# Scores of a hybrid attention kernel, issued two heads at a time in the two halves of the TensorE array

## The chip, the cores and the metric

The kernel runs on one core of one Trainium2 chip. The metric is the device time of one execution in microseconds, input and output included. A lower time is better.

## The reference, cut to what matters

Two layers of a streaming encoder, over 1024 prompt tokens and 32 sample tokens that also read a cache of 1024 keys. All of it is float32.

```python
# group A: 8 query heads, 2 kv heads, head size 64; the keys are picked per query by an indexer of 4 heads
dots  = einsum('bqhd,bld->bqhl', iq, ik_all)
score = einsum('bqh,bqhl->bql', iw, relu(dots)) * IDX_SCALE
score = where(admissible, score, -inf)           # chunk-causal, chunks of 64
_, idx = lax.top_k(score, topk)                  # 256 keys for each query
s = einsum('bqngd,bqknd->bngqk', qg, k_sel) * 64 ** -0.5
o = einsum('...', softmax(s), v_sel)
# group B: 4 heads over a window of 128 keys, with sinks; group M: 4 heads over 256 memory tokens
# x = x + (concat(A, B, M) * silu(gate)) @ w_out
```

## The kernel before

The queries are cut into tiles t = 0 to 7 of 128 rows and a tile 8 of 32 rows (the sample, SMP). A loop over the two layers holds one program for each engine, and every engine walks the same list STEPS in order, doing its own part of each step. The order of that list is therefore the order of each engine's queue, and semaphores tie the engines together.

The first part of a layer makes the keys. In the step KEYS t, TensorE projects a tile. NORM transposes a later tile, KEYS_T transposes the rotated keys, and CACHE transposes rows of the cache. Between these lie the steps INDEX: TensorE multiplies the queries of one indexer head by all keys of the tile into one PSUM buffer of 1024 columns, ScalarE takes the relu times a weight, and VectorE adds it into `bias`. A top-k by bisection follows (COUNT, on VectorE and ScalarE) beside the projections QUERIES and GATE on TensorE.

The second part is attention. The items of a tile are B, A0, M, A1 (A0 is kv group 0 with its four query heads, A1 is kv group 1). The scores of item i + 2 are made while item i is transposed and multiplied by its values:

- QK i, j: TensorE writes the scores of head j (for B and M, of all four heads) to a buffer `score_ps0` or `score_ps1`, which take turns (SCORE_USE). VectorE reads them with the bias added and keeps the row maximum (L1210), and that frees the buffer; ScalarE takes the exponential (L970). For M, VectorE only takes the maximum, and ScalarE reads the scores from PSUM (L983) and frees the buffer.
- SCALE: VectorE divides by the sum.
- PT i, g: TensorE transposes four blocks of 128 x 128 probabilities into `turn_ps0` or `turn_ps1`. ScalarE (L994) or VectorE (L1272) copies them to `work`: of five such groups in a row VectorE copies the second and the fourth (`a % 5 in (1, 3)`), and ScalarE the others.
- PV i, g: TensorE multiplies them by the values. It stands two groups behind PT.
- OUT t, c: TensorE's output projection of a finished tile, into a score buffer; MASK: VectorE work on a later tile's bias; ADD: VectorE adds the result to x (L1295) and frees the buffer.

A PT needs the copy of the PT two groups before it, since there are two turn buffers. A transposed key tile `akT` holds kv head 0 in partitions 0 to 63 and kv head 1 in 64 to 127. B and M, whose four heads alternate between the two halves, run both halves already (L771).

Of the kernel before, what the change touches and what calls it, by code (L numbers as in the profile page):

```python
# [5 lines left out]
ALU = mybir.AluOpType  # L6
# [7 lines left out]
P = 128  # L14
# [3 lines left out]
CHUNK, HD = 64, 64  # L18
# [45 lines left out]
def groups_of(item):  # L64
# [10 lines left out]
    parts = [whole[k:k + at_once] for k in range(0, len(whole), at_once)] + [[blk] for blk in blocks if blk[1] < P]  # L75
# [8 lines left out]
def score_steps(i):  # L84

    return [("QK", i, j) for j in range(4 if ITEMS[i][1] == "A" else 1)]


def attention_steps():
# [17 lines left out]
    steps += [("EXTRA",)] + [s for q in score_steps(1) for s in (q, ("SCALE",) + q[1:])]  # L107
    for i, it in enumerate(ITEMS):
        if waiting and waiting[0][1] == i:
            steps.append(waiting.pop())  # L110
        nxt = score_steps(i + 2) if i + 2 < len(ITEMS) else []
        groups, given = len(groups_of(it)), 0
        t = it[0]
        for g in range(groups):
# [8 lines left out]
            while given < len(nxt) and given * groups <= g * len(nxt):  # L123
                steps += [nxt[given]] + scale
                scale = [("SCALE",) + nxt[given][1:]]
                given += 1
            if g == groups - 1:
                for q in nxt[given:]:
                    steps += [q] + scale
                    scale = [("SCALE",) + q[1:]]  # L130
# [20 lines left out]

def plan():

    steps = [("SQUARE", 0), ("SQUARE", 1), ("NORM", 0), ("NORM", 1)]
    for t in range(TILES):

        index = [("INDEX", t - 2, h) for h in range(IDX_HEADS) if t - 2 in SEARCHED]
# [7 lines left out]
    steps += [("INDEX", NT - 1, h) for h in range(IDX_HEADS)] + [("KEYS_T", SMP)]  # L165

    for h, filler in enumerate([("QUERIES", 0), ("MEM", 0), ("MEM", 1)]):
        steps += [filler, ("INDEX", SMP, h)]
    steps.append(("INDEX", SMP, IDX_HEADS - 1))
# [41 lines left out]

QK_STEPS = [s[1:] for s in STEPS if s[0] == "QK"]
# [16 lines left out]
def hybrid_stream_kernel(nc, x_prompt, x_sample, mem_prompt, cache_a_k, cache_a_v, cache_idx_k,  # L229
# [4 lines left out]
    with ExitStack() as ctx:  # L234
# [118 lines left out]
        extra_free = sem("extra_free")  # L353
# [127 lines left out]
        with nc.Fori(0, DEPTH) as layer:  # L481
            with nc.Block() as block:
# [130 lines left out]
                def _(pe):  # L613
# [24 lines left out]
                    for step in STEPS:  # L638
# [69 lines left out]
                        elif kind == "INDEX":  # L708
                            t, h = step[1:]
                            if h == 0:  # L710
# [3 lines left out]
                            r, half, k0 = ROWS[t], HD * (h % 2), 0 if t < SMP else SEQ  # L714
                            out = score_buffer(step)
                            q = iqT[half:half + HD, h // 2, t * P:t * P + r]
                            for c in range(0, NKEYS[t], 512):
                                w = min(512, NKEYS[t] - c)
                                if c < 1024:
                                    o = out[0:r, c:c + w]  # L720
                                else:
                                    if h:
# [673 lines left out]
```

## Time and profile before

| | us |
|---|---|
| median of 3 timed runs (lowest, highest) | 1733.02 (1732.82, 1735.56) |
| span of the profiled execution | 1733.8 |
| TensorE busy in it | 1600.5 (92%) |
| VectorE busy | 1028.2 (59%) |
| ScalarE busy | 657.6 (38%) |
| mean granted TensorE clock | 0.950 of full |

The profiled execution's own time is its span; it lies 0.8 us above the median of the timed runs. TensorE is busy in nearly all slices. Its idle time is in the start, at the change of layer, at the end, and in short waits in the first and second part of each layer.

### The profile page before, as it was taken

The numbers are of one execution on the slowest core, as the hardware profiler recorded it, in microseconds if no ns is written. First come the engines' busy times: TensorE is split into PE (matmuls) and PEld (weight loads), VectorE is DVE, ScalarE is ACT, GpSimd is POOL, SyncE is SP. The second block draws the span as 40 slices with busy tenths as digits, with TensorE's granted clock in tenths as the row PEclk, the third lists the DMA queues.
The fourth block names the chain that finished last, engine by engine and source line by source line (L and its number), as shares of the span: only waits on it lengthen the run. The fifth ranks groups of instructions, "written<-read, shape, count | busy, mean of one in ns | idle before, by whom it ended". The sixth has DMA issues, their size and how long they took to land. (4 is left out here: it accounts for less than half of the span.)

```text
span 1733.8 us, 19271 instructions
## 1 busy us (share of the span) xinstructions
PE 1600.5 (92%) x6204; PEld 830.5 (48%) x6204; DVE 1028.2 (59%) x2687; ACT 657.6 (38%) x1626; POOL 118.7 (7%) x155
## 2 busy tenths in 40 slices
PE   3999999999889999999879999999997999999992
PEld 1444356566544444443334444665664444444450
DVE  1434526877667777766124443587765767777732
ACT  1223326766533332333112233476563333333322
POOL 0100003300000000000001000131000000000003
PEclk9998999999899999999779999999997999999976
DMA  8111310120411111000051004002004110111005
GB/s 275 44 36 32 128 45 1 52 83 38 171 38 37 37 37 37 18 20 19 18 187 49 23 22 143 25 1 110 38 38 158 37 49 25 37 37 37 19 5 223
DMA packets 80380, 105.22 MB, mean 61 GB/s; under 512 B 18672, under 2 KB 56784, under 8 KB 80208
## 3 DMA queue, kind: packets, MB, share of 16 engines
q1 hardware_dynamic: 80288, 104.04, 17.4%
q8 instruction: 52, 0.85, 0.2%
q14 instruction: 40, 0.33, 0.1%
HBM read 78.48 MB, written 29.97 MB: 63 GB/s over the span
## 5 line engine op out<-in xcount | busy, mean ns | idle before, releaser
L634 PE MATMUL score_ps<-w_slot,hT 128*128 128x512 f32 (+5 forms) x1152 | 436.3, 537 | 9.8 <-DMA w_slot<-in_w_in_dram 5.1
L634 PEld LDWEIGHTS score_ps<-w_slot,hT 128*128 128x128 f32 (+1 forms) x1152 | 209.9, 185 | 222.8 <-issue 214.0
L634 PE MATMUL score_ps<-w_slot,work 128*128 128x512 f32 (+1 forms) x576 | 268.7, 622 | 0.5 <-ACT prob_bm L983 0.5
L970 ACT ACTIVATE hT<-hT,neg_top 128x128 f32<-128x128 f32 (+8 forms) x144 | 118.2, 821 | 379.0 <-DVE neg_top L1219 378.7
L1114 DVE TENSOR_SCALAR_CACHE_REDUCE work<-bias,trial 128x384 f32<-128x384 f32 (+3 forms) x256 | 225.9, 883 | 6.9
L848 ACT ACTIVATE work<-bias,neg_trial 128x768 bf16<-128x768 f32 (+2 forms) x192 | 198.4, 1043 | 64.0 <-DVE neg_trial L1110 64.0
L758 PE MATMUL score_ps<-akT,query_mem 64*128 64x512 f32 (+4 forms) x448 | 193.1, 549 | 13.2 <-ACT prob_bm L983 6.7
L634 PEld LDWEIGHTS score_ps<-w_slot,work 128*128 128x128 f32 (+1 forms) x576 | 106.8, 191 | 149.2 <-issue 148.8
L699 PE MATMUL score_ps<-hT,w_slot 128*128 128x352 f32 x448 | 135.2, 460 | 1.4 <-ACT gate_raw L959 1.4
L1210 DVE CUSTOM_DVE_ANT_0 hT<-score_ps,bias 128x128 f32<-128x128 f32 (+8 forms) x144 | 115.6, 803 | 34.9 <-PE score_ps L758 34.4
L758 PEld LDWEIGHTS score_ps<-akT,query_mem 64*128 64x128 f32 (+1 forms) x448 | 71.8, 184 | 112.4 <-issue 92.3
L629 PE MATMUL turn_ps<-ident,hT 128*128 128x128 f32 (+1 forms) x720 | 110.0, 283 | 12.8 <-ACT work L994 11.2
L629 PEld LDWEIGHTS turn_ps<-ident,hT 128*128 128x128 f32 (+1 forms) x720 | 74.9, 149 | 90.4 <-issue 77.6
L699 PEld LDWEIGHTS score_ps<-hT,w_slot 128*128 128x128 f32 x448 | 84.8, 190 | 48.4 <-issue 1.7
L812 PE MATMUL out_a_ps<-work,a_v_sb 128*64 128x256 f32 (+1 forms) x720 | 105.1, 391 | 0.0
L1295 DVE TENSOR_TENSOR gate_raw<-score_ps,gate_raw 128x512 f32<-128x512 f32 (+1 forms) x36 | 24.8, 690 | 126.6 <-PE score_ps L634 126.5
L895 ACT COPY work<-score_ps 128x64 f32<-128x64 f32 (+5 forms) x126 | 23.0, 293 | 199.6 <-PE score_ps L634 199.6
L994 ACT COPY work<-turn_ps 128x512 f32<-128x512 f32 (+1 forms) x134 | 73.4, 563 | 28.0 <-PE turn_ps L629 28.0
L1259 DVE TENSOR_SCALAR hT<-hT,inv_sum 128x128 f32<-128x128 f32 (+8 forms) x144 | 78.7, 546 | 5.1
L725 PE MATMUL score_ps<-query_mem 64*128 64x512 f32 (+2 forms) x192 | 80.3, 567 | 1.3 <-ACT prob_bm L927 1.3
L1005 POOL TENSOR_SCALAR meansq<-sumsq 128x1 f32<-128x1 f32 (+1 forms) x22 | 10.4, 473 | 842.1 <-ACT work L858 842.1
L629 PE MATMUL turn_ps<-ident,gate_raw 128*128 128x128 f32 (+1 forms) x176 | 26.2, 299 | 44.0 <-DVE gate_raw L1134 39.5
(165 smaller groups left out, 1723.3 us busy)
## 6 DMA issues: line engine op xcount, KB each, us to landing
gate_raw<-x_scratch SPq DMA_DIRECT2D x32, 512.0 KB, 3.7
w_slot<-in_w_in_dram SPq DMA_DIRECT2D x8, 2048.0 KB, 9.4
gate_scratch<-gate_raw SPq DMA_DIRECT2D x16, 528.0 KB, 2.7
w_slot<-in_w_out_dram SPq DMA_DIRECT2D x4, 2048.0 KB, 11.0
work<-gate_scratch SPq DMA_DIRECT2D x16, 512.0 KB, 4.6
x_scratch<-gate_raw SPq DMA_DIRECT2D x16, 512.0 KB, 2.6
hT<-x_scratch SPq DMA_DIRECT2D x8, 512.0 KB, 8.1
out_dram<-hT SPq DMA_DIRECT2D x8, 512.0 KB, 4.6
```

The costliest lines, as they stand in the source:

```text
L629: last = nc.tensor.transpose(flat[0:c, pitch * i:pitch * i + r], src, ident[0:r, 0:r])
L634: last = nc.tensor.matmul(out[:, 0:cols], lhs(k), w[:, k, 0:cols], start=(k == 0), stop=(k == KD - 1))
L699: last = nc.tensor.matmul(o, w[:, k, :], hT_v[:, k, THIRD * c:THIRD * (c + 1)], start=(k == 0), stop=(k == KD - 1))
L725: last = nc.tensor.matmul(o, q, ikT[half:half + HD, k0 + c:k0 + c + w], start=True, stop=True)
L758: last = nc.tensor.matmul(out[0:r, c:c + w], q, akT[HD * g:HD * (g + 1), k0 + c:k0 + c + w], start=True, stop=True)
L812: last = nc.tensor.matmul(out[HD * u:HD * (u + 1)], v, p.rearrange("p (h n) -> p h n", h=2), start=first and m == 0, stop=final and m == l ...
L848: ins = nc.scalar.activation(signs[c][0:r, 0:NKEYS[t]], bias[0:r, KEY_OFF[t]:KEY_OFF[t + 1]], ACT.Sign, bias=neg_trial[0:r, i:i + 1], accu ...
L970: nc.scalar.activation(p, p, ACT.Exp, bias=neg_b[0:r, j:j + 1], scale=SM_SCALE, accum_out=sums[t % 2][0:r, cols]).then_inc(prob_done, 1)
L994: nc.scalar.copy(prob_t[a % 3][0:w, 0:n], bank.rearrange("p k n -> p (k n)")[0:w, 0:n]).then_inc(free, 1)
L1114: linked(nc.vector.tensor_scalar(tie_a[0:ROWS[t], 0:NKEYS[t]], scored(c), value[0:ROWS[t], c:c + 1], None, ALU.is_ge, ALU.add, accum_out=c ...
L1210: ins = nc.vector.tensor_tensor_reduce(p[:, 0:m], ps[0:r, 0:m], bias[0:r, k0:k0 + m], 1.0, -3.4e38, ALU.add, ALU.max, top_b[0:r, j:j + 1])
L1259: ins = nc.vector.tensor_scalar(p, p, inv_sum[b][0:r, at], None, ALU.mult)
```

## The change

An A item is no longer one kv group with its four heads, but two heads of each kv group. The table of an A item's groups now holds, for one key block, two heads of each kv group, and `query head = 2 * u + g`. QK steps of A come in rounds of two: the first step of a round waits for both score buffers and issues the matmuls of two heads in turn, one from partitions 0 to 63 and one from 64 to 127; the second step issues nothing on TensorE. The values are multiplied in four matmuls of 128 columns where there were two of 256.

INDEX steps change in the same way. One step is now a pair of heads and at most 512 keys, and both heads share one score buffer. There are therefore 2 such steps for tiles 2 and 3, 4 for tiles 4 to 7, and 6 for the sample, where each tile had 4. The sample's last 32 keys no longer go to another bank, and its relu goes to `prob_bm` instead of `work`; the wait for the stores of the keys that ScalarE had there is now VectorE's at TOPK. ScalarE takes two relus and VectorE two sums for each step.

```diff
     whole = [blk for blk in blocks if blk[1] == P]
+    rest = [[blk] for blk in blocks if blk[1] < P]
+    if item[1] == "A":
+        if rest:
+            cut = [part for g in range(2) for part in [[(g, b, w) for b, w in whole]] + [[(g, b, w)] for (b, w), in rest]]
+        else:
+            flat = [(g, b, w) for g in range(2) for b, w in whole]
+            cut = [flat[k:k + 2 * at_once] for k in range(0, len(flat), 2 * at_once)]
+        return [[(2 * u + g, b, w) for g, b, w in part for u in range(2)] for part in cut]
...
+def score_rounds(i):
+    steps = score_steps(i)
+    return [steps[k:k + 2] for k in range(0, len(steps), 2)]
...
             while given < len(nxt) and given * groups <= g * len(nxt):
-                steps += [nxt[given]] + scale
-                scale = [("SCALE",) + nxt[given][1:]]
+                steps += nxt[given] + scale
+                scale = scales(nxt[given])
                 given += 1
...
+def index_steps(t):
+    return [("INDEX", t, hp, c) for hp in range(IDX_HEADS // 2) for c in range(-(-NKEYS[t] // 512))]
...
@@ TensorE, INDEX @@
-            t, h = step[1:]
+            t, hp, c = step[1:]
...
+            for u in range(2):
+                half = slice(HD * u, HD * (u + 1))
+                last = nc.tensor.matmul(out[0:r, 512 * u:512 * u + w],
+                                        iqT[half, hp, t * P:t * P + r],
+                                        ikT[half, k0:k0 + w], start=True, stop=True)
...
@@ TensorE, QK of an A item @@
+                if j % 2:
+                    continue
+                pair = [score_buffer(step), score_buffer(("QK", i, j + 1))]
+                k0, m, head = 0 if t < SMP else SEQ, min(NKEYS[t], 1024), 2 * g + j // 2
+                for c in range(0, m, 512):
+                    w = min(512, m - c)
+                    for u, out in enumerate(pair):
+                        half = slice(HD * u, HD * (u + 1))
+                        last = nc.tensor.matmul(out[0:r, c:c + w], aqT[half, head, t * P:t * P + r],
+                                                akT[half, k0 + c:k0 + c + w], start=True, stop=True)
+                        if c + w == m:
+                            last.then_inc(score_full, 1)
+                continue
...
@@ TensorE, PV of an A item @@
+                for m, (h, b, w) in enumerate(group):
+                    u, kv = h // 2, h % 2
+                    v = a_v_sb[0:w, (b if t < SMP else NT + b), HD * kv:HD * (kv + 1)]
+                    last = nc.tensor.matmul(out_a_ps[HD * u:HD * (u + 1), 2 * kv + g, 0:r], v,
+                                            prob_t[a % 3][0:w, r * m:r * (m + 1)],
+                                            start=b == 0, stop=b == final_b)
...
@@ VectorE, TOPK @@
             for b in range(2):
+                dve.wait_ge(kv_stored[b], 16 * kv_dmas(b, TILES))
```

TensorE's queue in tile 6, behind the output projection OUT 4, 1, before (names are tiles; the last number is the columns of a matmul; the semaphores that a row waits for stand in brackets):

```order
L634 MATMUL score_ps1<-w_slot1,work 128x512 x7
L758 MATMUL score_ps0<-akT,query_mem 128x512 [waits score_free0]
L758 MATMUL score_ps0<-akT,query_mem 128x384
L629 MATMUL turn_ps1<-ident,hT 128x128 [waits turn_free1,prob_scaled]
L629 MATMUL turn_ps1<-ident,hT 128x128 x3
L800 MATMUL out_bm_ps<-work,mv_sb 64x128 [waits turn_free1]
L800 MATMUL out_bm_ps<-work,mv_sb 64x128 x3
L629 MATMUL turn_ps0<-ident,hT 128x128 [waits turn_free0]
L629 MATMUL turn_ps0<-ident,hT 128x128 x3
L800 MATMUL out_bm_ps<-work,mv_sb 64x128 [waits turn_free0]
L800 MATMUL out_bm_ps<-work,mv_sb 64x128 x3
L758 MATMUL score_ps1<-akT,query_mem 128x512 [waits score_free1]
```

The same place in the changed kernel:

```order
L660 MATMUL score_ps1<-w_slot1,work 128x512 x7
L782 MATMUL score_ps0<-akT,query_mem 128x512 [waits score_free1,score_free0]
L782 MATMUL score_ps1<-akT,query_mem 128x512
L782 MATMUL score_ps0<-akT,query_mem 128x384
L782 MATMUL score_ps1<-akT,query_mem 128x384
L655 MATMUL turn_ps1<-ident,hT 128x128 [waits turn_free1,prob_scaled]
L655 MATMUL turn_ps1<-ident,hT 128x128 x3
L827 MATMUL out_bm_ps<-work,mv_sb 64x128 [waits turn_free1]
L827 MATMUL out_bm_ps<-work,mv_sb 64x128 x3
L655 MATMUL turn_ps0<-ident,hT 128x128 [waits turn_free0]
L655 MATMUL turn_ps0<-ident,hT 128x128 x3
```

The first QK row now also waits for `score_free1`, the buffer that OUT has just filled, and the second head's matmuls, which stood behind two transpositions, stand between those of the first.

ScalarE's queue in tile 6 before, from the exponentials of item B over the four heads of A0 (L970 is an exponential of an A head, L994 the copy of a transposed group):

```order
L983 ACTIVATE prob_bm0,sums0<-prob_bm0,neg_top0 128x256 x4
L994 COPY work<-turn_ps1 128x512 [waits pv_done,turn_full]
L970 ACTIVATE hT,sums0<-hT,neg_top2 128x896 [waits neg_top_done]
L994 COPY work<-turn_ps1 128x512 [waits pv_done,turn_full]
L994 COPY work<-turn_ps0 128x512 [waits pv_done,turn_full]
L970 ACTIVATE hT,sums0<-hT,neg_top2 128x896 [waits neg_top_done] x2
L994 COPY work<-turn_ps0 128x512 [waits pv_done,turn_full]
L970 ACTIVATE hT,sums0<-hT,neg_top2 128x896 [waits neg_top_done]
L994 COPY work<-turn_ps0 128x512 [waits pv_done,turn_full]
```

The same place in the changed kernel:

```order
L1007 ACTIVATE prob_bm0,sums0<-prob_bm0,neg_top0 128x256 x4
L1018 COPY work<-turn_ps1 128x512 [waits pv_done,turn_full]
L994 ACTIVATE hT,sums0<-hT,neg_top2 128x896 [waits neg_top_done] x2
L1018 COPY work<-turn_ps1 128x512 [waits pv_done,turn_full]
L1018 COPY work<-turn_ps0 128x512 [waits pv_done,turn_full]
L994 ACTIVATE hT,sums0<-hT,neg_top2 128x896 [waits neg_top_done] x2
L1018 COPY work<-turn_ps0 128x512 [waits pv_done,turn_full] x2
```

Two exponentials now stand ahead of the first copy, where there was one.

TensorE's queue behind the projection KEYS 4, where the indexer scores of tile 2 (384 keys) are made, before; `gate_raw` is NORM, `work` is KEYS_T (4 and 3 blocks) and then CACHE:

```order
L725 MATMUL score_ps1<-query_mem 128x384 [waits score_free1,turn_free0]
L629 MATMUL turn_ps1<-ident,gate_raw0 128x128 [waits turn_free1,x_normed]
L629 MATMUL turn_ps1<-ident,gate_raw0 128x128 x3
L629 MATMUL turn_ps0<-ident,gate_raw0 128x128 [waits turn_free0]
L629 MATMUL turn_ps0<-ident,gate_raw0 128x128 x3
L725 MATMUL score_ps0<-query_mem 128x384 [waits score_free0]
L629 MATMUL turn_ps1<-ident,work 128x128 [waits turn_free1,rope_done]
L629 MATMUL turn_ps1<-ident,work 128x128 x3
L629 MATMUL turn_ps0<-ident,work 128x128 [waits turn_free0]
L629 MATMUL turn_ps0<-ident,work 128x128 x2
L725 MATMUL score_ps1<-query_mem 128x384 [waits score_free1]
L629 MATMUL turn_ps1<-ident,work 128x128 [waits turn_free1]
```

The same place in the changed kernel:

```order
L745 MATMUL score_ps1<-query_mem 128x384
L655 MATMUL turn_ps1<-ident,gate_raw0 128x128 [waits turn_free1,x_normed]
L655 MATMUL turn_ps1<-ident,gate_raw0 128x128 x3
L655 MATMUL turn_ps0<-ident,gate_raw0 128x128 [waits turn_free0]
L655 MATMUL turn_ps0<-ident,gate_raw0 128x128 x3
L745 MATMUL score_ps0<-query_mem 128x384 [waits score_free0]
L745 MATMUL score_ps0<-query_mem 128x384
L655 MATMUL turn_ps1<-ident,work 128x128 [waits turn_free1,rope_done]
L655 MATMUL turn_ps1<-ident,work 128x128 x3
L655 MATMUL turn_ps0<-ident,work 128x128 [waits turn_free0]
L655 MATMUL turn_ps0<-ident,work 128x128 x2
L655 MATMUL turn_ps1<-ident,work 128x128 [waits turn_free1]
```

The indexer rows that stood between KEYS_T and CACHE, and behind CACHE, are gone: their heads are in the two earlier steps.

## Rows read from the trace of the kernel before

**Rows 1.** Busy time by stretch: us, then PE, PEld, DVE, ACT, POOL, clock, DMA

```profile
109.90:216.80 106.90, 101.58 (x308) 46.31 (x307) 51.59 (x101) 36.00 (x96) 4.93 (x8) 0.95 0.21 68
457.00:830.00 373.00, 355.56 (x1595) 170.91 (x1596) 265.50 (x687) 131.00 (x356) 0.00 (x0) 0.94 0.14 47
```

**Rows 2.** Groups of TensorE instructions by shape: count, busy us, mean ns, idle

```profile
L771 PE MATMUL score_ps<-mkT,mqT 64*128 64x256 f32 x128 | 18.2, 402 | 2.0 <-ACT gate_raw L959 1.5 <-DVE top L1210 0.5
L758 PE MATMUL score_ps<-akT,query_mem 64*128 64x256 f32 x64 | 20.3, 413 | 1.6 <-DVE top L1210 1.1 <-DVE gate_raw L1295 0.4
L812 PE MATMUL out_a_ps<-work,a_v_sb 128*64 128x256 f32 x576 | 94.9, 408 | 0.0
L800 PE MATMUL out_bm_ps<-work,mv_sb 128*64 128x128 f32 x256 | 21.3, 285 | 0.0
```

**Rows 3.** The page's costliest groups, the two that the change packs

```profile
L758 PE MATMUL score_ps<-akT,query_mem 64*128 64x512 f32 (+4 forms) x448 | 193.1, 549 | 13.2 <-ACT prob_bm L983 6.7
L725 PE MATMUL score_ps<-query_mem 64*128 64x512 f32 (+2 forms) x192 | 80.3, 567 | 1.3 <-ACT prob_bm L927 1.3
```

**Rows 4.** Timeline of TensorE, attention of layer 1: start, us, instruction, idle before

```profile
668.11 1.13 PE L771 MATMUL score_ps<-bkT,bqT 64*128 64x256 f32 x8
...
671.51 7.13 PE L634 MATMUL score_ps<-w_slot,work 128*128 128x512 f32 x16
678.58 1.77 PE L758 MATMUL score_ps<-akT,query_mem 64*128 64x512 f32 x4
680.28 0.66 PE L629 MATMUL turn_ps<-ident,hT 128*128 128x128 f32 x4
...
682.64 1.77 PE L758 MATMUL score_ps<-akT,query_mem 64*128 64x512 f32 x4
...
698.97 0.63 PE L629 MATMUL turn_ps<-ident,hT 128*128 128x128 f32 x4 [1.39 <-ACT work L994]
...
700.11 8.83 PE L634 MATMUL score_ps<-w_slot,work 128*128 128x512 f32 x16
...
720.83 1.13 PE L771 MATMUL score_ps<-bkT,bqT 64*128 64x256 f32 x8
```

**Rows 5.** Timeline of VectorE and ScalarE in the same tile

```profile
678.74 0.69 DVE L1295 TENSOR_TENSOR gate_raw<-score_ps,gate_raw 128x512 f32<-128x512 f32 x1 [0.36 <-PE score_ps L634]
...
684.52 1.08 DVE L1210 CUSTOM_DVE_ANT_0 hT<-score_ps,bias 128x896 f32<-128x896 f32 x1
...
685.72 0.69 DVE L1272 COPY work<-turn_ps 128x512 f32<-128x512 f32 x1
685.83 1.04 ACT L970 ACTIVATE hT<-hT,neg_top 128x896 f32<-128x896 f32 x1 [2.03 <-DVE neg_top L1219]
...
696.42 0.47 ACT L983 ACTIVATE prob_bm<-score_ps,neg_top 128x256 f32<-128x256 f32 x1 [1.82 <-DVE neg_top L1241]
...
698.23 0.60 ACT L994 COPY work<-turn_ps 128x512 f32<-128x512 f32 x1
```

**Rows 6.** Busy time at the start of OUT 5, 0, columns as in rows 1

```profile
700.00:704.00 4.00, 4.00 (x7) 1.66 (x6) 3.89 (x7) 0.56 (x2) 0.00 (x0) 0.57 0.00 0
```

**Rows 7.** Timeline of the indexer's first slot, tile 2, layer 1

```profile
109.91 0.91 PE L725 MATMUL score_ps<-query_mem 64*128 64x384 f32 x2
110.75 1.09 PE L629 MATMUL turn_ps<-ident,gate_raw 128*128 128x128 f32 x8
...
112.17 0.42 DVE L1182 TENSOR_SCALAR bias<-prob_bm,iw_sign 128x384 f32<-128x384 f32 x1 [10.90 <-ACT prob_bm L927]
112.62 1.29 DVE L1146 TENSOR_TENSOR hT<-turn_ps,gamma 128x512 f32<-128x512 f32 x2
112.72 0.58 ACT L927 ACTIVATE prob_bm<-score_ps,iw_abs 128x384 f32<-128x384 f32 x1 [0.59 <-PE score_ps L725]
113.46 1.05 PE L629 MATMUL turn_ps<-ident,work 128*128 128x128 f32 x7 [0.77 <-DVE hT L1146]
...
116.77 1.55 PE L634 MATMUL score_ps<-w_slot,hT 128*128 128x512 f32 x3
```

More of the change, by code:

```diff
@@ L155, in plan @@
     for t in range(TILES):
-        index = [("INDEX", t - 2, h) for h in range(IDX_HEADS) if t - 2 in SEARCHED]
+        index = index_steps(t - 2) if t - 2 in SEARCHED else []
         steps += [("SQUARE", t + 2), ("KEYS", t)] + index[0:1] + [("NORM", t + 2)] + index[1:2]
@@ L164, in plan @@
         steps += index[3:4] + [("ROPE", t)]
-    steps += [("INDEX", NT - 1, h) for h in range(IDX_HEADS)] + [("KEYS_T", SMP)]
+    steps += index_steps(NT - 1) + [("KEYS_T", SMP)]
+    last = index_steps(SMP)
     for h, filler in enumerate([("QUERIES", 0), ("MEM", 0), ("MEM", 1)]):
-        steps += [filler, ("INDEX", SMP, h)]
-    steps.append(("INDEX", SMP, IDX_HEADS - 1))
+        steps += [filler] + last[2 * h:2 * h + 2]
+    assert len(last) == 6
     steps += [("TOPK",), ("MEM_T", 0), ("MEM_T", 1)]
@@ new lines, in _ @@
+                            out = score_buffer(step)
+                            for hh in range(4):
+                                half = HD * (hh % 2)
+                                rows = slice(half, half + HD)
+                                if what == "B":
+                                    q = bqT[rows, hh // 2, t * P:t * P + r]
+                                    k0 = SEQ if t == SMP else P * max(t - 1, 0)
+                                    k = bkT[rows, k0:k0 + (P if t == 0 else 2 * P if t < SMP else P + DEC)]
+                                else:
+                                    q = mqT[rows, hh // 2, t * P:t * P + r]
+                                    k = mkT[rows, int(t == SMP), hh // 2, :]
+                                last = nc.tensor.matmul(out[0:r, 256 * SLOT[hh]:256 * SLOT[hh] + k.shape[1]], q, k,
+                                                        start=True, stop=True)
@@ new lines, in _ @@
+                            r, n, u = ROWS[t], NKEYS[t], INDEX_STEPS.index(step)
+                            w = min(512, n - 512 * c)
+                            scores_taken(dve, step)
+                            s = bias[0:r, KEY_OFF[t] + 512 * c:KEY_OFF[t] + 512 * c + w]
+                            for k in range(2):
+                                rl = index_relu[u % 2][0:r, 512 * k:512 * k + w]
+                                sign = iw_sign[0:r, t, 2 * hp + k:2 * hp + k + 1]
+                                if (hp, k) == (0, 0):
+                                    ins = nc.vector.tensor_scalar(s, rl, sign, None, ALU.mult)
+                                else:
+                                    ins = nc.vector.scalar_tensor_tensor(out=s, in0=rl, scalar=sign, in1=s,
+                                                                         op0=ALU.mult, op1=ALU.add)
+                                signal(ins, score_added, 2 * u + k + 1)
@@ L1190, in _ @@
+                            if hp == IDX_HEADS // 2 - 1 and 512 * c + w == n and t < SMP:
+                                link(nc.vector.memset(s[0:CHUNK, w - CHUNK:w], NEG))
                         elif kind == "TOPK":
+                            for b in range(2):
+                                dve.wait_ge(kv_stored[b], 16 * kv_dmas(b, TILES))
                             for t in range(TILES):
```

103 lines of the change are left out of this document (26 added, 77 removed).

## The prediction

> **What bounds the kernel now.** I read the busy time by stretch first. TensorE is busy for 355.56 of 373 us of attention and 101.58 of 106.9 us of the stretch with the indexer, VectorE for 265.50 and 51.59 [rows 1]. So TensorE sets the time, and the two groups that the change packs are 193.1 + 80.3 us of its busy time in both layers [rows 3]. Then I looked whether packing works on this chip in this kernel. The M scores already alternate between the halves: 128 instructions of 256 columns are busy 18.2 us, 142 ns each, where the A scores of the same shape, all in one half, take 20.3 us for 64, 317 ns each [rows 2]. That is a factor of 2.2. Halving both groups gives (193.1 + 80.3) / 2 = 137 us, and 1733.8 - 137 = 1597 us would be the time if TensorE never waited for anything new. Last I read the timeline of one tile, because 95% busy with 71% on VectorE leaves little slack, and the change also decides when scores arrive.
>
> **The change part by part.** The sum is made against the profiled execution, 1733.8 us, 0.8 above the median.
>
> Values of A: four matmuls of 128 columns replace two of 256. M does just that: 83 ns each (21.3 / 256) against 165 ns (94.9 / 576) [rows 2]. Four of the one are two of the other: 0.
>
> Score matmuls in attention, tile 6 (896 keys) as the worked case. A head takes 680.28 - 678.58 = 1.70 us from start to start [rows 4]; a pair should take the same. Eight heads per tile become four pairs: -6.8 us.
>
> What follows a pair: let T be the end of its matmuls. VectorE needs 685.72 - 684.52 = 1.20 us for one head's read, the exponential starts 685.83 - 684.52 = 1.31 us after the read, and lasts 1.04 us [rows 5]. ScalarE's copy of the transposition behind the QK stands after the exponentials, and TensorE's next transposition into that buffer started 698.97 - 698.23 = 0.74 us after such a copy began [rows 4, 5]. Before, that transposition could go at T + 1.31 + 1.04 + 0.74 = T + 3.1, and TensorE reached it at about T + 4.0, since two transpositions, two value steps (about 0.585 us each, 682.64 - 680.28 = 2.36 for four [rows 4]) and the next head's 1.70 lay ahead. There was no wait. Now both reads and both exponentials come first: T + 1.20 + 1.31 + 1.04 + 0.74 = T + 4.3, and the next head is gone from between, so TensorE is there at T + 2.3. It waits 2.0 us. Where VectorE is the copier, the copy follows the second read (T + 2.4 + 0.7) and the wait is 0.8.
>
> Walking tile 6 through with these prices, in the order of the queue:
> - The first pair behind OUT 4,1 needs the buffer that OUT filled. ADD starts at 678.74 and takes 0.69 [rows 5], so the pair starts 0.9 us after 678.58: +0.9. In the old order the head went to the other buffer.
> - Behind this pair and behind the next, ScalarE is the copier: +2.0 and +2.0.
> - The pair behind QK M needs M's buffer, which ScalarE frees after four exponentials, 696.42 to 698.23 [rows 5]. TensorE would wait 1.1 us. The wait of 1.39 us for the same exponentials at 698.97 [rows 4] goes: -0.3.
> - Behind the third pair comes OUT 5,0, 7.1 us long, which hides the copy. But VectorE now has two reads, the scaling of M and of two heads ahead of its MASK, and that makes ADD about 3 us late behind OUT's end; the third transposition behind OUT needs a copy that stands behind ADD: +2.2.
> - Behind the fourth pair VectorE copies: +0.8.
>
> Sum: -6.8 + 0.9 + 4.0 - 0.3 + 2.2 + 0.8 = +0.8 us on a tile that took 720.83 - 668.11 = 52.72. The gain is given back as waits. VectorE's waits for the exponentials go, but it was not the engine that set the time. The other tiles walked in the same way, each with its own number of keys and its own copiers, give these estimates: tiles 0 and 1 together -2.4, tile 2 +0.8, tile 3 +0.7, tile 4 -4.4 (there VectorE copies after two of the pairs), tile 5 -1.4, tile 6 between -0.9 and +0.8, tile 7 +0.7, sample +2. That is about -5 us per layer, with an error of perhaps 10, since each tile has some 15 steps that could each be 0.2 off.
>
> The clock: behind the 1.39 us wait the granted clock fell to 0.57 over four us, and OUT took 8.83 instead of 7.13 [rows 4, 6]: 1.7 us lost, TensorE running at 1.2 GHz of 2.4 for a while. Before, waits as long as that come in few tiles; after, my walk has some 18 of 1.4 us or more in each layer. Each costs between 0 (if it is followed by another wait that swallows it) and 1.7. I take 0.8: +14 us per layer, and take 0 and 24 for the range.
>
> The Trainium skill's "TensorEngine Tiling (Array Packing)", section PSUM Bottleneck, speaks against this change: tiling speeds up TensorE but not the evacuation of PSUM, which may become the limit. By the page's theoretical factor alone, up to 2, the sum would be the 1597 us above; by its warning it would be nearer the walk.
>
> Indexer, slot of tile 2: four heads at 110.75 - 109.91 = 0.84 us become two pairs, -1.7. ScalarE's second relu (0.58) and VectorE's second sum now come before the evacuation of NORM (1.29 for two, from 112.62), so KEYS_T waits 1.9 instead of 0.77 [rows 7], and CACHE, which followed another head, waits 1.5 for VectorE's copies. -1.7 + 1.1 + 1.5 = +0.9. Tile 3 is the same, +1.0. From tile 4 on there are as many steps as before, half of them short, and the sum turns to about -0.4, -0.6 and (tiles 6 and 7) -1.0. The sample's four long scores turn into six short steps of two heads: about -3 by the same walk. In all -3 us per layer, between -10 and +6. The wait for stores at TOPK is for transfers issued long before: 0.
>
> Sum for two layers: 2 x (-5 + 14 - 3) = +12. I forecast 1746 us.
>
> **The rivals.**
>
> Waits smaller than walked, or no more loss by the clock: 2 x (-5 - 3) = -16 gives 1718, and with waits half as long up to 1700. For it speaks that a clock at half during small steps ahead of a wait is swallowed by the wait, and that the mean clock over attention is 0.94 already, waits and all [rows 1]. Against it speaks the slow OUT behind the one wait of 1.39 us [rows 4]. 25%.
>
> TensorE stays the bound, and the 137 us come through for the most part: 1597 to 1680. For it: factor 2.2 in [rows 2], and VectorE is idle for 29% of attention. Against it: one tile's order of reads, exponentials and copies, each with its row. 8%.
>
> Equal: the waits and the gain cancel within 3.5 us, 1730 to 1737. 12%.
>
> That the halves do not run together is excluded by [rows 2] for float32 and these shapes. The forecast itself is the case on the slower side; it has one mechanism, the copy behind two reads and two exponentials. It decides from the point where that wait exceeds the head saved: 2.0 against 1.70 in tile 6, and the clock's loss on top. 55%, from 1738 to 1785.
>
> **How the numbers follow.** 0.2% of 1733 is 3.5 us, and a measurement of this kernel can hardly tell less from nothing. Faster: 0.25 + 0.08 = 0.33. Same: 0.12. Slower: 0.55. The likeliest case's own range is 1738 to 1785. The bounds of the unknown costs are 2 x (-15 + 0 - 10) = -50 and 2 x (5 + 24 + 6) = +70, that is 1684 to 1804; leaving out about 2 in 10 I take 1695 to 1780.
>
> **What the profile after would show.** TensorE's busy time by shape: the A scores and the indexer scores at about half of 193.1 and 80.3. If they are not near half, packing failed. The transposition's idle time over both layers, with ScalarE's or VectorE's copy named as what ended it, should grow to 60 us or more. The pair behind OUT should show a wait of 0.9 us for L1295's successor, and the pair behind QK M one of 1 to 2 us for ScalarE. VectorE's wait for the exponential before the reciprocal should shrink. The mean granted clock in attention should fall from 0.94 to about 0.90. If instead OUT keeps 7.1 us and the clock stays at 0.94, the second term is wrong and the time is near 1718. What would make the whole wrong is a TensorE that gets ahead of its copies less often than my walk of the other tiles says, since only tile 6 is worked out here in full.

## The result, and the profile after

The changed kernel takes 1767.95 us, median of 4 runs (1764.66 to 1778.76), against 1732.92 (1730.51 to 1735.56) for the kernel before beside it: a ratio of 1.0213, 95% interval 1.0171 to 1.0254. It is slower, as forecast, and by 35 us where 12 were forecast. The profiled execution spans 1767.0 us against 1733.8, and that difference of 33 us is what the traces can explain.

The page after, groups of TensorE's instructions over the whole span (line, engine, operation, out<-in, shapes, count | busy us, mean ns | idle us just before them and what ended it):

```profile
L782 PE MATMUL score_ps<-akT,query_mem 64*128 64x512 f32 (+4 forms) x448 | 104.9, 576 | 57.2 <-ACT prob_bm L1007 33.3 <-DVE gate_raw L1321 17.1 <-DVE top L1235 6.2
L745 PE MATMUL score_ps<-query_mem 64*128 64x512 f32 (+5 forms) x208 | 52.3, 590 | 2.6 <-ACT prob_bm L955 1.3 <-ACT mv_sb L910 1.1
L655 PE MATMUL turn_ps<-ident,hT 128*128 128x128 f32 (+1 forms) x720 | 116.2, 293 | 41.9 <-ACT work L1018 33.7 <-DVE work L1298 8.0
L655 PE MATMUL turn_ps<-ident,prob_bm 128*128 128x128 f32 (+2 forms) x280 | 48.9, 304 | 12.5 <-ACT work L1018 6.8 <-DVE prob_bm L1289 4.0 <-DVE work L1298 1.4
L655 PE MATMUL turn_ps<-ident,work 128*128 128x128 f32 (+1 forms) x284 | 44.2, 291 | 33.5 <-DVE hT L1170 14.9 <-DVE mqT L1170 8.5 <-DVE query_mem L1194 7.9
L835 PE MATMUL out_a_ps<-work,a_v_sb 128*64 128x128 f32 (+2 forms) x1440 | 118.5, 297 | 0.0
```

Packing did what it says: the A scores are busy 104.9 us where they were 193.1, the indexer scores 52.3 where they were 80.3 [rows 3]. What is new stands in the last column. The A scores wait 57.2 us (13.2 before) for buffers, and the three kinds of transpositions 41.9 + 12.5 + 33.5 = 87.9 us, mostly with a copy by ScalarE or VectorE as what ended the wait. The first two kinds are attention's; the third, `turn_ps<-ident,work`, stands in the part with the keys and the indexer. In the kernel before, the same three groups wait less:

```profile
L629 PE MATMUL turn_ps<-ident,hT 128*128 128x128 f32 (+1 forms) x720 | 110.0, 283 | 12.8 <-ACT work L994 11.2 <-DVE hT L1259 1.5
L629 PE MATMUL turn_ps<-ident,prob_bm 128*128 128x128 f32 (+2 forms) x280 | 47.6, 298 | 7.0 <-DVE prob_bm L1263 5.3 <-ACT work L994 1.7
L629 PE MATMUL turn_ps<-ident,work 128*128 128x128 f32 (+1 forms) x284 | 41.8, 281 | 8.7 <-DVE hT L1146 5.7 <-DVE query_mem L1170 3.0
```

That was 28.5 us. So A scores and transpositions wait 103 us more, 25 of them (33.5 for 8.7) in the third kind; with the indexer's part alone changed (first experiment) it waits 33.3 too. The whole account by the pages: TensorE is busy 1516.7 us for 1600.5, 84 less, and idle 250 us for 133, 117 more. 117 - 84 = 33. The 84 are less than the 116 that the two packed groups save. The values of A take 13 more (118.5 for 105.1) and all other groups together 9 more. The last 10 are no work: time in which two groups overlap counts in both of them but once in TensorE's total, and there is less of it after.

Tile 6 after, timeline of TensorE (start, us, instruction, idle before), to be read against [rows 4]:

```profile
665.60 1.13 PE L798 MATMUL score_ps<-bkT,bqT 64*128 64x256 f32 x8
...
677.08 1.77 PE L782 MATMUL score_ps<-akT,query_mem 64*128 64x512 f32 x8 [0.93 <-DVE gate_raw L1321]
...
683.03 0.66 PE L655 MATMUL turn_ps<-ident,hT 128*128 128x128 f32 x4 [1.81 <-ACT work L1018]
...
690.19 0.66 PE L655 MATMUL turn_ps<-ident,hT 128*128 128x128 f32 x4 [1.86 <-ACT work L1018]
...
696.08 1.77 PE L782 MATMUL score_ps<-akT,query_mem 64*128 64x512 f32 x8 [1.24 <-ACT prob_bm L1007]
...
710.38 0.66 PE L655 MATMUL turn_ps<-ident,hT 128*128 128x128 f32 x4 [1.86 <-DVE work L1298]
...
716.51 0.66 PE L655 MATMUL turn_ps<-ident,hT 128*128 128x128 f32 x4 [0.84 <-DVE work L1298]
717.69 1.13 PE L798 MATMUL score_ps<-bkT,bqT 64*128 64x256 f32 x8
```

The chain behind the first wait, VectorE and ScalarE:

```profile
678.86 1.09 DVE L1235 CUSTOM_DVE_ANT_0 hT<-score_ps,bias 128x896 f32<-128x896 f32 x1 [1.92 <-PE score_ps L782]
...
680.07 1.08 DVE L1235 CUSTOM_DVE_ANT_0 hT<-score_ps,bias 128x896 f32<-128x896 f32 x1
...
680.18 1.04 ACT L994 ACTIVATE hT<-hT,neg_top 128x896 f32<-128x896 f32 x1 [8.66 <-DVE neg_top L1245]
...
681.38 1.04 ACT L994 ACTIVATE hT<-hT,neg_top 128x896 f32<-128x896 f32 x1
...
682.42 1.05 ACT L1018 COPY work<-turn_ps 128x512 f32<-128x512 f32 x2
```

Both heads are ready at 678.8. VectorE reads them one behind the other, ScalarE's second exponential starts at 681.38, and only then, at 682.42, comes the copy for which the transposition at 683.03 waits. Tile 6 takes 717.69 - 665.60 = 52.09 us after, and 52.72 before: the eight heads take half the time, and 0.6 us of that is left.

Where the 33 us came in, busy time by stretch, with the columns of [rows 1]; first of before, then of after. The stretches are layer 1's tiles 0 to 7, its sample tile with the last three projections, from there to attention of layer 2, and the same two stretches of layer 2:

```profile
440.30:774.50 334.20, 317.33 (x1387) 156.57 (x1388) 235.20 (x628) 125.35 (x339) 0.00 (x0) 0.95 0.15 51
774.50:859.10 84.60, 82.99 (x410) 37.10 (x408) 40.92 (x98) 19.36 (x47) 0.00 (x0) 0.88 0.05 16
859.10:1283.80 424.70, 397.63 (x1313) 220.31 (x1312) 232.23 (x614) 178.95 (x419) 50.99 (x58) 0.97 0.19 64
1283.80:1617.70 333.90, 316.95 (x1387) 156.70 (x1387) 235.16 (x628) 125.31 (x339) 0.00 (x0) 0.95 0.15 51
1617.70:1702.30 84.60, 82.99 (x410) 37.03 (x408) 40.92 (x98) 19.38 (x47) 0.00 (x0) 0.88 0.05 16
```

```profile
443.10:775.10 332.00, 283.02 (x1633) 157.27 (x1632) 234.75 (x630) 126.64 (x341) 0.00 (x0) 0.95 0.15 52
775.10:868.20 93.10, 80.50 (x522) 42.51 (x520) 39.47 (x97) 19.38 (x45) 0.00 (x0) 0.87 0.05 15
868.20:1299.50 431.30, 390.06 (x1313) 216.34 (x1312) 238.48 (x638) 180.90 (x439) 49.60 (x58) 0.94 0.19 63
1299.50:1639.50 340.00, 289.54 (x1635) 159.19 (x1636) 234.62 (x630) 126.63 (x341) 0.00 (x0) 0.93 0.15 50
1639.50:1735.60 96.10, 83.92 (x522) 44.11 (x520) 39.47 (x97) 19.38 (x45) 0.00 (x0) 0.83 0.04 15
```

Up to attention of layer 1 it is +2.8 (443.1 - 440.3). Then -2.2, +8.5, +6.6, +6.1 and +11.5: the full tiles come out about even in layer 1 and 6 us longer in layer 2, the sample tile is 20 us longer in both layers together, and the part with the indexer 6.6.

### The profile page after: what moved, and what is told of

The parts are those of the page before. It is cut to its first block and busy times, and to the rows that moved or that the text cites. A ratio compares the mean times of both kernels' runs of the same rounds, so it can differ in the third digit from the quotient of the medians.

```text
span 1767.0 us, 20875 instructions
## 1 busy us (share of the span) xinstructions
PE 1516.7 (86%) x6924; PEld 835.6 (47%) x6924; DVE 1036.7 (59%) x2737; ACT 664.1 (38%) x1668; POOL 116.3 (7%) x155
## 5 line engine op out<-in xcount | busy, mean ns | idle before, releaser
L660 PE MATMUL score_ps<-w_slot,hT 128*128 128x512 f32 (+5 forms) x1152 | 441.2, 542 | 12.9 <-ACT prob_bm L955 7.6
L660 PE MATMUL score_ps<-w_slot,work 128*128 128x512 f32 (+1 forms) x576 | 262.2, 610 | 1.3 <-DVE top L1235 1.0
L994 ACT ACTIVATE hT<-hT,neg_top 128x128 f32<-128x128 f32 (+8 forms) x144 | 117.9, 819 | 323.0 <-DVE neg_top L1245 321.5
L1235 DVE CUSTOM_DVE_ANT_0 hT<-score_ps,bias 128x128 f32<-128x128 f32 (+8 forms) x144 | 115.6, 803 | 96.1 <-PE score_ps L782 96.1
L782 PE MATMUL score_ps<-akT,query_mem 64*128 64x512 f32 (+4 forms) x448 | 104.9, 576 | 57.2 <-ACT prob_bm L1007 33.3
L655 PE MATMUL turn_ps<-ident,hT 128*128 128x128 f32 (+1 forms) x720 | 116.2, 293 | 41.9 <-ACT work L1018 33.7
L835 PE MATMUL out_a_ps<-work,a_v_sb 128*64 128x128 f32 (+2 forms) x1440 | 118.5, 297 | 0.0
L1018 ACT COPY work<-turn_ps 128x512 f32<-128x512 f32 x136 | 75.1, 566 | 87.9 <-PE turn_ps L655 87.9
L1205 DVE TENSOR_SCALAR bias<-prob_bm,iw_sign 128x512 f32<-128x512 f32 (+5 forms) x26 | 12.9, 496 | 142.2 <-ACT prob_bm L955 142.0
L835 PEld LDWEIGHTS out_a_ps<-work,a_v_sb 128*64 128x64 f32 (+1 forms) x1440 | 79.5, 156 | 27.5 <-issue 26.3
L782 PEld LDWEIGHTS score_ps<-akT,query_mem 64*128 64x128 f32 (+1 forms) x448 | 41.2, 194 | 105.2 <-issue 97.3
L1298 DVE COPY work<-turn_ps 128x512 f32<-128x512 f32 (+1 forms) x92 | 58.6, 637 | 26.2 <-PE turn_ps L655 26.2
```

Source lines behind the costliest of these rows:

```text
L655: last = nc.tensor.transpose(flat[0:c, pitch * i:pitch * i + r], src, ident[0:r, 0:r])
L660: last = nc.tensor.matmul(out[:, 0:cols], lhs(k), w[:, k, 0:cols], start=(k == 0), stop=(k == KD - 1))
L782: last = nc.tensor.matmul(out[0:r, c:c + w], aqT[half, head, t * P:t * P + r], akT[half, k0 + c:k0 + c + w], start=True, stop=True)
L835: last = nc.tensor.matmul(out_a_ps[HD * u:HD * (u + 1), 2 * kv + g, 0:r], v, prob_t[a % 3][0:w, r * m:r * (m + 1)], start=b == 0, stop=b = ...
L994: nc.scalar.activation(p, p, ACT.Exp, bias=neg_b[0:r, j:j + 1], scale=SM_SCALE, accum_out=sums[t % 2][0:r, cols]).then_inc(prob_done, 1)
L1018: nc.scalar.copy(prob_t[a % 3][0:w, 0:n], bank.rearrange("p k n -> p (k n)")[0:w, 0:n]).then_inc(free, 1)
```

## The experiments

Times are medians; "before" is the kernel before on the same chip.

**The indexer's part alone.** The kernel before with the index steps, the scores by pairs and their relus and sums as in the change; attention is untouched. One line of the edit stands for it:

```diff
...
-        index = [("INDEX", t - 2, h) for h in range(IDX_HEADS) if t - 2 in SEARCHED]
+        index = index_steps(t - 2) if t - 2 in SEARCHED else []
...
```

> The kernel before with the indexer's part of the change alone; attention is that of before. My walk of the indexer's slots gave -3 us per layer: 1727 us, between 1720 and 1735. The trace after speaks for a loss (KEYS of 14.3 us and more behind waits of 1.9 us, second layer about 8 us late when the queries begin): by it 1738 to 1748. If the indexer is free of any effect, 1733.

Measured: 1742.23, ratio 1.0065 (1.0048 to 1.0083). The forecast of a gain of 6 falls, the trace's reading holds. TensorE in layer 2, tile 2's slot:

```profile
962.79 1.06 PE L635 MATMUL turn_ps<-ident,work 128*128 128x128 f32 x7 [1.88 <-DVE hT L1139]
965.51 1.11 PE L635 MATMUL turn_ps<-ident,work 128*128 128x128 f32 x4 [1.67 <-DVE query_mem L1163]
966.42 15.44 PE L640 MATMUL score_ps<-w_slot,hT 128*128 128x512 f32 x32
```

In the kernel before the last of these is

```profile
965.87 13.20 PE L634 MATMUL score_ps<-w_slot,hT 128*128 128x512 f32 x32
```

The two waits are those of the walk (1.9 and 1.5 forecast). What the walk left out is that 32 projection matmuls behind them took 15.44 us instead of 13.20, at a granted clock of 0.85 for 1.00. The indexer's term had no clock in it. Over the whole execution TensorE is idle 29 us more than in the kernel before and busy 23 us less (1577.1 for 1600.5); whether the walk's waits hold in the later slots isn't shown here.

**The attention part alone.** The other half of the diff: groups, rounds, pairs and values. One line of it:

```diff
...
-        nxt = score_steps(i + 2) if i + 2 < len(ITEMS) else []
+        nxt = score_rounds(i + 2) if i + 2 < len(ITEMS) else []
...
```

> The kernel before with the attention part of the change alone; the indexer is that of before. By the tile periods of the trace after (+5.7 us in layer 1, +17.3 in layer 2, a part of it from a different phase of the clock) 1750 to 1762. If the indexer's pairing is what loses, 1733 to 1740.

Measured: 1763.38, ratio 1.0178 (1.0147 to 1.0208), just above the range given. The two parts cost 11 and 32 us, which make 43; together they are 35. The last section shows differences of that size between equal pieces of work.

**Order without packing.** Only the order is that of the change:

```diff
...
+def score_rounds(i):
+    steps = score_steps(i)
+    return [steps[k:k + 2] for k in range(0, len(steps), 2)]
...
-                steps += [nxt[given]] + scale
-                scale = [("SCALE",) + nxt[given][1:]]
+                steps += nxt[given] + scale
+                scale = scales(nxt[given])
...
```

> The kernel before with only the order changed: A scores in rounds of two heads, their scalings behind both, as in the change, but every head issued by itself in one half of the array, with its own buffer wait, and the groups and values as before. Theory of the waits: the copy of a transposition stands behind two reads and two exponentials here too, so the stall of about 2 us per round appears and nothing is saved in the scores: 1733 + 23 (attention's loss after) + 88 (busy time of A scores, 193.1 less 104.9) - 13 (values not split), about 1830, from 1800 to 1850. Rival, that the packed matmuls themselves or the split values lose the time and the order is harmless: 1733 to 1750.

Measured: 1724.01, ratio 0.9952 (0.9928 to 0.9977). It lies 106 us below the expectation and 76 below its range, and is most instructive. Tile 6, TensorE and ScalarE:

```profile
673.18 3.27 PE L769 MATMUL score_ps<-akT,query_mem 64*128 64x512 f32 x8
676.38 0.66 PE L640 MATMUL turn_ps<-ident,hT 128*128 128x128 f32 x4
...
679.46 0.66 PE L640 MATMUL turn_ps<-ident,hT 128*128 128x128 f32 x4 [0.66 <-ACT work L1005]
```

```profile
676.30 1.05 ACT L981 ACTIVATE hT<-hT,neg_top 128x896 f32<-128x896 f32 x1 [7.67 <-DVE neg_top L1230]
...
677.81 1.04 ACT L981 ACTIVATE hT<-hT,neg_top 128x896 f32<-128x896 f32 x1 [0.37 <-DVE neg_top L1230]
...
678.85 1.05 ACT L1005 COPY work<-turn_ps 128x512 f32<-128x512 f32 x2
```

The eight matmuls are two heads, one behind the other, so the first head's read runs while the second is still being made, and its exponential starts (676.30) as the second ends (676.38). The copy comes 678.85 - 676.38 = 2.5 us after the scores' end, not 682.42 - 678.79 = 3.6. The wait is 0.66, not 1.81. I had taken the waits of the packed kernel for those of its order. So the order is not what loses: the heads' coming together is, in an order that gives neither ScalarE nor VectorE anything else to do first. In tile 6 all waits sum to 0.66 + 0.68 + 0.94 = 2.3 us here and 0.93 + 1.81 + 1.86 + 1.24 + 0.19 + 1.86 + 0.84 = 8.7 after. 6.4 more, against 4 x (3.20 - 1.71) = 6.0 saved in the scores. That is nearly the whole account of this tile (51.29 and 52.09 us). That this kernel is 7 us faster than before (15 between the profiled executions) is no gain in waits: TensorE is idle 7 us more (140.5 for 133.3) and busy 22 less with the same matmuls, at a mean clock of 0.960 for 0.950.

**The second head's read and exponential behind the next transposition.** From the kernel after, in the list of steps:

```diff
...
+            m = n + 2
+            if steps[m][0] == "PT" and steps[m][1] != a[1]:
+                m += 1
+                while steps[m][0] == "PV":
+                    m += 1
+                steps.insert(m, b)
+                del steps[n + 1]
...
```

> The kernel after, with the second head's read and exponential (the step issues nothing on TensorE) moved behind the transposition and the values that follow the pair, so that the transposition's copy stands behind one read and one exponential. Theory of the waits: the stall of 2.0 us behind a pair falls to 0.8 and a smaller one of up to 0.6 appears at the next transposition; 0.6 to 1.2 us at some 34 pairs per layer, half of them at a place where it counts, with less lost by the clock: 1768 - 45 = 1723, from 1705 to 1745. If the loss is in the buffers behind OUT and QK M, or in the values' groups, it stays within 8 us of 1768.

Measured: 1751.56, ratio 1.0118 (1.0095 to 1.0141). 16 us came back, a third of what was hoped, outside the range. The transpositions of A wait 27.5 us for 41.9, but the scores 65.7 for 57.2. The read is what frees the score buffer, so a read that comes later frees it later.

**Only the second exponential and the scalings later.** ScalarE's exponentials of A became a step of their own, as did the pair on TensorE; the reads stay where they were.

```diff
-                        elif kind == "QK":
+                        elif kind in ("QK", "EXP"):
...
+                            if what == "A" and kind == "QK":
+                                continue
                             act.wait_ge(neg_top_done, QK_STEPS.index((i, j)) + 1)
...
-    return steps + attention_steps()
+    return steps + attention_order()
```

The steps behind OUT 4, 1 of this table (P pair, Q read, X exponential, T transposition, V values, S scaling, M mix; item and head or group):

```text
O4.1 K4.1 D4.1 P25.0 Q25.0 X25.0 Q25.1 T23.0 V22.0 S24.0 X25.1 T23.1 V22.1 M5.1 S25.0 S25.1 T23.2 V23.0
```

> The kernel after, pairs and all, with one thing moved: of each pair ScalarE's second exponential, and VectorE's two scalings, stand one transposition later in the queues (the reads stay). TensorE's order is that of after. Theory of the waits: the copy of the transposition behind a pair now stands behind one exponential. A walk of the queues of the three engines with the durations of the trace after gives 67 us of waits per layer in after and 53 here, and 12 waits over 1.3 us for 22: 1768 - 28 and some 10 for the clock, 1730, from 1715 to 1745. Rival, that packing itself or the values' split costs what was lost: 1768.

Measured: 1716.93, ratio 0.9898 (0.9861 to 0.9935). The mechanism is shown: TensorE does exactly what it does after, ScalarE and VectorE do the same instructions, a few of them a transposition later, and 51 us come back, more than the 38 expected. By the traces TensorE is idle 30 us less, where 28 were expected, and busy 21 us less with the same matmuls, at a mean clock of 0.945 for 0.935, where 10 were expected for the clock. How much of it is the exponentials' and how much the scalings' no run tells. In tile 6 the two waits of 1.81 and 1.86 are now

```profile
673.99 0.66 PE L699 MATMUL turn_ps<-ident,hT 128*128 128x128 f32 x4 [0.62 <-ACT work L1063]
...
680.71 0.66 PE L699 MATMUL turn_ps<-ident,hT 128*128 128x128 f32 x4 [1.42 <-ACT work L1063]
```

**A planned order.** The same kernel with a table for all of attention, found by a search over a walk of the three queues with durations read from the trace. Behind OUT 4, 1:

```text
O4.1 D4.1 T23.0 S24.0 P25.0 V22.0 T23.1 Q25.0 Q25.1 V22.1 M5.1 X25.0 S25.0 X25.1 T23.2 V23.0 T23.3 P25.2 Q25.2
```

The mask (K) no longer stands before ADD (D), a transposition stands between ADD and the pair, and two transpositions lie between the pair and its first exponential.

> The kernel after with the order of attention's steps given by a table, which a search over the same walk of the three queues found: TensorE, ScalarE and VectorE do the same instructions as in after; the pairs, ScalarE's exponentials, VectorE's reads, scalings and masks stand elsewhere between the transpositions. The walk gives 23 us of waits per layer for 67, and 2 waits over 1.3 us for 22. Theory of the waits: 1768 - 2 x 44 - some 20 for the clock = 1660, from 1640 to 1695. If packing has a price of its own, in the matmuls or the clock, it stays above 1720.

Measured: 1654.97, ratio 0.9535 (0.9501 to 0.9569): 5 us from the expectation, and 113 us below the kernel after with the same instructions on TensorE, in another order: here the pairs and the reads moved too. Its groups:

```profile
L699 PE MATMUL turn_ps<-ident,hT 128*128 128x128 f32 (+1 forms) x720 | 107.8, 278 | 9.0 <-DVE hT L1330 8.7 <-DVE work L1343 0.2
L826 PE MATMUL score_ps<-akT,query_mem 64*128 64x512 f32 (+4 forms) x448 | 97.0, 538 | 31.3 <-ACT prob_bm L1052 17.6 <-DVE top L1280 6.4 <-DVE gate_raw L1366 4.9
```

In the full tile of [rows 4] (43.91 us for 52.09) three waits are left, of 0.48, 0.65 and 0.19 us, and none is for a copy.

**The same with the indexer of before.**

> As the planned order, with the indexer's part of the change undone. The indexer's part alone cost 11 us in its own run, so 11 less than the planned order with it: about 1650 if that is 1660. If its cost was a matter of phase with what follows, the two are equal within 4 us.

Measured: 1649.89, ratio 0.9498 (0.9460 to 0.9536). 5 us less, where the indexer's part alone cost 11: between the two expectations.

**The sample tile as before.** In the kernel after, the sample's scores, groups and values one by one:

```diff
-    if item[1] == "A":
+    if item[1] == "A" and item[0] < SMP:
...
-    return [steps[k:k + 2] for k in range(0, len(steps), 2)]
+    n = 2 if ITEMS[i][0] < SMP else 1
+    return [steps[k:k + n] for k in range(0, len(steps), n)]
```

> The kernel after with the sample tile's scores, groups and values as in the kernel before (heads one by one, two values steps of 64 columns for four of 32); all other tiles paired. The sample's stretch was 8.5 us longer in layer 1 of after and 11.5 in layer 2; if that is the sample's own pairing (three waits of 3 us for ScalarE's copy, and values of 8.3 us for 5.1) it comes back: 1768 - 20 = 1748, from 1742 to 1756. The walk of the prediction had the sample at +2 per layer, by which it would be 1764.

Measured: 1742.15, ratio 1.0046 (1.0022 to 1.0070): 26 us come back. The ten runs lie in two groups, five from 1738.2 to 1738.8 us and five from 1745.5 to 1748.1, and the median falls between them; the profiled one is of the upper group and 22 us shorter than the kernel after. From item B of the sample to the end of the layer's last projection it takes 84.0 and 84.7 us, as in the kernel before, for 93.1 and 96.2 after; that is 20.6 of the 22. The sample after, TensorE:

```profile
793.44 0.66 PE L655 MATMUL turn_ps<-ident,hT 128*128 128x128 f32 x4 [2.98 <-ACT work L1018]
...
805.15 0.85 PE L655 MATMUL turn_ps<-ident,hT 128*128 128x128 f32 x4 [3.03 <-ACT work L1018]
...
832.32 0.70 PE L655 MATMUL turn_ps<-ident,prob_bm 32*128 32x32 f32 x8 [2.88 <-ACT work L1018]
832.95 1.92 PE L835 MATMUL out_a_ps<-work,a_v_sb 128*64 128x32 f32 x32
```

With the sample as before (the places that answer to the first two):

```profile
805.02 0.66 PE L656 MATMUL turn_ps<-ident,hT 128*128 128x128 f32 x4 [0.48 <-ACT work L1030]
...
809.62 0.66 PE L656 MATMUL turn_ps<-ident,hT 128*128 128x128 f32 x4 [0.35 <-ACT work L1030]
...
833.84 1.12 PE L856 MATMUL out_a_ps<-work,a_v_sb 128*64 128x64 f32 x16
```

Three waits of 3 us for 0.8 together, and 32 values matmuls of 32 columns in 1.92 us for 16 of 64 in 1.12, both at a granted clock of 0.50.

**The control: a planned order without packing.** The kernel before, its steps in a table by the same search.

> The control for the planned orders: the kernel before (heads one by one, each in one half of the array, groups, values and indexer of before), with its attention steps in a table that the same search found for it, ScalarE's exponentials free to stand later as there. The walk gives 10 us of waits per layer and 366 us of TensorE's time, against 23 and 340 for the planned pairs. If pairing is worth what the walk says, this is 2 x 27 us slower than the planned pairs with the indexer of before (1650), less some 8 for the clock, since there are fewer waits: 1696, from 1680 to 1712. If the gain of the planned kernel was the order's alone, the two are equal.

Measured: 1686.78, ratio 0.9734 (0.9689 to 0.9778). 1687 was within the range. The planned pairs (1649.89) are 37 us faster than this, so of their gain of 84 us over before about 47 are the order's, which the kernel before could have had too (by this run 48), and 37 are packing's.

**A longer search, and the sample one by one in it.**

> The planned pairs with the indexer of before, with a table from a longer search: 338 us per layer by the walk for 340. 1650 - 3 = 1647; equal to the shorter search within what can be measured.

> The same, with the sample tile's scores, groups and values one by one as in the kernel before, and its own table. In the change's order this gave 20 us back. By the walk, which has no clock in it, the planned order has hidden that already: 342 us per layer for 338, so 1655. If the many small values steps of the paired sample still hold the clock down, it is faster than 1647.

Measured: 1640.01, ratio 0.9456 (0.9416 to 0.9496), 7 us below the expectation, and 1638.94, ratio 0.9443 (0.9405 to 0.9481), 16 us below its own: the two are equal, where the walk had the second 8 us longer. With an order that keeps its waits away, the sample's pairing neither costs nor gains anything that can be measured. The longer search is 10 us below the shorter one, on another chip and with ratios whose intervals overlap; the unpacked kernel wasn't given it. The best version beats the kernel before by some 95 us and the kernel after by some 128.

## Why the prediction was right, and where its sizes were off

The forecast case came: TensorE waits for copies that stand behind two reads and two exponentials, and the gain is given back. That part of the mechanism is shown. That the sum came out on the slower side owes something to luck: the full tiles with the clock, which were to bring the loss, brought 4 us of the 33, and 29 came from the sample and the indexer, which stood at +4 and -6. The steps:

- **Packing works.** A 256-column form of the A scores now takes 11.5 / 64 = 180 ns for 317 [rows 2]; over all shapes 104.9 for 193.1, a factor of 1.84.
- **The walk of tile 6.** Forecast 0.9, 2.0, 2.0, 1.1, 2.2, 0.8; measured 0.93, 1.81, 1.86, 1.24, 1.86, 0.84. The waits come out within 0.4 us each. The sum was +0.8; the tile came out at 52.09 and, in layer 2, 53.74, for 52.7: -0.6 and +1.1.
- **The other tiles.** Tiles 0 to 7 were forecast at about -6 per layer before the clock. Measured -2.2 and +6.1 with it, so clock and errors of the walk took 4 and 12 there. In layer 1 tiles 0 to 6 come within 2 us of the forecast; tile 7 is 3.8 us longer (57.42 for 53.63) where 0.7 was forecast. The transpositions of attention wait 41.9 + 12.5 = 54.4 us, 19.8 before, where 60 or more were forecast.
- **Values of A at 0.** Wrong by 13 us over both layers: 118.5 us for 105.1. 1152 matmuls of 128 columns are 101.9 us, 88 ns each, where 83 were taken from M's (in the planned order they are 94.7 us, 82 ns each, so this excess isn't the splitting's); the other 16.9 are the sample's, where 32 columns take 54 ns (13.8 / 256) and 64 columns, with the sample as before, 71 (10.2 / 144). Part of this may be hidden where TensorE waits anyway.
- **The sample at +2** is the step that failed most: +8.5 and +11.5. The walk was the full tile's. Here reads and exponentials are over 1,024 columns or more; the wait behind a pair is 3.0 us (2.9 to 3.0) and not 2.0, in three places; and its last groups have twice the matmuls. Undoing it gave 20.6 us in its own stretches.
- **The indexer at -3** had the wrong sign: 11 us slower for both layers where 6 faster was forecast. In the slot that was read the waits were right and the clock behind them was left out.
- **The clock at +14 per layer** is the other term that failed. The waits it was reckoned from were there: TensorE waits 1.4 us or longer 18 times between 440 and 850 us, 4 times before. Their price was not. I expected a mean of 0.90 in attention and a slow OUT 5, 0; the stretch of [rows 1] shows 0.95 after, that of [rows 6] 1.00, and OUT took 7.11 us. The prediction names this as the sign that its second term is wrong and the time near 1718, and by the full tiles of layer 1 it was. The whole of tile 6, with waits of 1.81 and 1.86 us, ran at a granted clock of 1.00, while in tile 7 the rows behind waits of 2.03 and 2.23 us ran at 0.57 and 0.56. The clock was lower than before in layer 2's tiles (0.93 for 0.95), in the sample of layer 2 (0.83 for 0.88) and between the layers (0.94 for 0.97), and over the whole span (0.935 for 0.950).
- **What VectorE gains is worth nothing:** its wait for exponentials ahead of the reciprocal fell from 62.1 to 11.6 us, and its wait for A scores grew from 34.9 to 96.1.

The rows of tile 7 behind the second of its long waits (the same kinds of rows take 0.66 us each in tile 6):

```profile
771.24 1.07 PE L655 MATMUL turn_ps<-ident,hT 128*128 128x128 f32 x4 [2.23 <-ACT work L1018]
772.24 1.12 PE L835 MATMUL out_a_ps<-work,a_v_sb 128*64 128x128 f32 x8
```

The forecast was +12, and 33 came. By stretches: the sample 20 for 4, the indexer's stretches 9 (2.8 + 6.6) for -6, the full tiles with their clock 4 for 14 or so (-12 for the walk, some 26 for the clock): 33 for 12. So the mechanism held, in tile 6 to the single wait; the terms of the sample, the indexer and the clock were mis-sized, and their errors cancelled in part.

The Trainium skill's "TensorEngine Tiling (Array Packing)", section PSUM Bottleneck, warned that packing speeds up TensorE and not the evacuation of PSUM. The runs bear out half of it. The bottleneck after was not the engines that empty PSUM: VectorE was busy 59% of the span and ScalarE 38%. It was the order of the queues, since the same work in another order gave 113 us back.

## What to carry to other kernels

When two results that used to come one behind the other come together, look at what the consumers' queues hold behind them: the first consumer step of the pair used to run under the producer's second one, and now both stand in front of everything else. If little can be moved, put the second exponential and the scalings behind the copy and leave the reads that free a buffer where they are: that gave 51 us here, and delaying the second read and exponential together only 16. A search over the whole order, matmuls and reads too, gave 113. And before judging such a change by its first order, give it an order of its own; then compare it with the old kernel given the same care.

## What the runs showed of the hardware

The clock is not fixed by the work alone. The same tiles, with the same instructions, shapes and waits (the data differ), took different times in the two layers of one execution of the kernel after. Tiles 4 and 6:

```profile
574.90:617.80 42.90, 38.22 (x232) 21.53 (x230) 32.51 (x86) 15.01 (x42) 0.00 (x0) 0.96 0.11 38
...
665.60:717.70 52.10, 43.37 (x280) 24.09 (x278) 39.17 (x87) 18.25 (x43) 0.00 (x0) 1.00 0.09 31
```

```profile
1435.20:1479.60 44.40, 39.72 (x230) 21.97 (x228) 32.49 (x86) 14.98 (x42) 0.00 (x0) 0.92 0.11 37
...
1527.80:1581.50 53.70, 44.95 (x278) 24.55 (x276) 39.12 (x87) 18.25 (x43) 0.00 (x0) 0.97 0.09 30
```

VectorE and ScalarE are busy to 0.1 us the same, TensorE 1.5 us more each time, with a granted clock of 0.92 and 0.97 for 0.96 and 1.00: part of its time was granted at 1.2 GHz instead of 2.4. Over tiles 1 to 7 it is 301.2 against 309.2 us. With the sample as before, layer 1 had the long pattern (27.72, 37.16, 40.06, 44.41 us for tiles 1 to 4) and layer 2 the short one (26.81, 35.59, 38.55, 42.88). With attention alone packed, layer 2 took the short times in tiles 1 to 3 (26.76, 35.59, 38.55) and the long ones in tiles 4 to 6 (44.43, 48.15, 53.73), so one layer can hold both. What decides isn't known. The executions of one kernel differ in the same way: the ten runs of the kernel with the sample as before are near 1738 us at a mean clock of 0.943 or 0.944 and near 1747 at 0.937 to 0.939. That may be why the parts' costs add up no better than to 8 us here; no run shows it.
